# Value projection on the un-normalised residual, with the token's factor put on at the copy out; the routing norm likewise

**Profiler page.** The page is one execution under the profiler, slowest core; times in us unless marked ns, Lnnn a source line. Parts: engine busy times, 40 slices in busy tenths (PEclk is TensorE's granted clock), DMA queues, the critical chain, the costliest instruction groups (busy, mean ns, idle before and its releaser), DMA issues.

```text
span 1647.8 us, 23908 instructions
## 1 busy us (share of the span) xinstructions
PE 1613.0 (98%) x9544; PEld 1420.8 (86%) x9544; DVE 1280.3 (78%) x1103; ACT 1040.6 (63%) x914; POOL 15.6 (1%) x16
## 2 busy tenths in 40 slices
PE   7999989999899998999999999999999999999998
PEld 6999989999899997888888888888888888888887
DVE  5985763445697566987988987987987987987986
ACT  5545443544554625777777777777777777777774
POOL 0000100000000010000000000000000000000000
PEclk9999999999999997999999999999999999999999
DMA  8543545555354451999999999999999999999994
GB/s 291 166 150 131 173 133 182 180 194 187 124 159 145 137 179 60 366 367 338 366 367 339 365 366 338 365 365 338 366 366 338 365 366 338 365 366 339 364 366 177
DMA packets 182147, 452.56 MB, mean 275 GB/s; under 512 B 6992, under 2 KB 80720, under 8 KB 181968
## 3 DMA queue, kind: packets, MB, share of 16 engines
q1 hardware_dynamic: 182096, 451.82, 76.3%
HBM read 450.74 MB, written 1.05 MB: 274 GB/s over the span
## 4 chain that ended last, share of the span: by engine, by line
PE 97%; DVE 2%; ACT 0%; issue 0%; DMA 0%; DVEq 0%; ACTq 0%
PE bank L293 30%; PE bank L294 29%; PE bank L295 29%; PE bank L1347 2%; PE bank L1368 1%; PE bank L1389 1%; PE bank L1084 1%; DVE h_full L655 1%; PE bank L1201 1%; DVE rinv L645 0%; PE bank L1192 0%; PE bank L1185 0%; PE bank L1135 0%; DVE w_low L283 0%; PE bank L1184 0%; DVE h_low L650 0%
## 5 line engine op out<-in xcount | busy, mean ns | idle before, releaser
L283 DVE TENSOR_TENSOR w_low<-raw,w_high 128x2048 fp32r<-128x2048 f32 x427 | 959.0, 2292 | 129.3 <-ACT w_high L279 129.0
L279 ACT ACTIVATE w_high<-raw 128x2048 fp32r<-128x2048 f32 x427 | 803.3, 1918 | 134.1 <-DMA raw<-exp_w 132.2
L293 PE MATMUL bank<-w_high,hg_high 128*128 128x512 f32 x896 | 352.9, 394 | 0.7 <-issue 0.7
L294 PE MATMUL bank<-w_low,hg_high 128*128 128x512 f32 x896 | 350.1, 391 | 0.0
L295 PE MATMUL bank<-w_high,hg_low 128*128 128x512 f32 x896 | 350.0, 391 | 0.0
L293 PE MATMUL bank<-h_high,w_high 128*128 128x256 f32 x1056 | 301.9, 286 | 5.6 <-DVE h_low L650 4.8
L295 PE MATMUL bank<-h_high,w_low 128*128 128x256 f32 x1056 | 295.5, 280 | 0.0
L294 PE MATMUL bank<-h_low,w_high 128*128 128x256 f32 x1056 | 295.5, 280 | 0.0
L293 PEld LDWEIGHTS bank<-h_high,w_high 128*128 128x128 f32 x1056 | 201.1, 190 | 12.3 <-issue 10.7
L294 PEld LDWEIGHTS bank<-h_low,w_high 128*128 128x128 f32 x1056 | 199.8, 189 | 1.6 <-issue 1.4
L293 PEld LDWEIGHTS bank<-w_high,hg_high 128*128 128x128 f32 x896 | 168.9, 189 | 36.0 <-issue 0.9
(11 more groups left out here) (250 smaller groups left out, 1525.9 us busy)
## 6 DMA issues: line engine op xcount, KB each, us to landing
raw<-exp_w SPq DMA_DIRECT2D x336, 1024.0 KB, 5.1
raw<-w_in SPq DMA_DIRECT2D x42, 1024.0 KB, 5.2
raw<-ffn_w SPq DMA_DIRECT2D x33, 1024.0 KB, 5.3
raw<-w_out SPq DMA_DIRECT2D x8, 1024.0 KB, 5.0
raw<-w_br_attn SPq DMA_DIRECT2D x4, 1024.0 KB, 5.1
raw<-w_br_pool SPq DMA_DIRECT2D x2, 1024.0 KB, 4.7
raw<-w_br_conv SPq DMA_DIRECT2D x2, 1024.0 KB, 5.5
cst<-consts SPq DMA_DIRECT2D x1, 1280.0 KB, 13.5
```

The costliest lines, as they stand in the source:

```text
L279: nc.scalar.activation(wh[c % RING][:], raw[c % RING][:], ACT.Copy).then_inc(s["high_done"], 1)
L283: nc.vector.tensor_tensor(wl[c % RING][:], raw[c % RING][:], wh[c % RING][:].bitcast(F32), ALU.subtract).then_inc(s["split_done"], 1)
L293: pe.matmul(dst, lh, rh, start=start and i == 0, stop=False)
L294: pe.matmul(dst, lh, rl, start=False, stop=False)
```

**Timings so far.**

| what | value |
|---|---|
| time, median of 3 | 1642.52 us (1641.66 to 1648.16) |
| profiled execution | 1649.6 us, its span 1647.8 us |
| TensorE busy | 1613.0 us, 98% of the span |
| VectorE busy | 1280.3 us, 78% |
| ScalarE busy | 1040.6 us, 63% |
| DMA, mean | 275 GB/s over the span |

**Task.**

```python
def rms_norm(x, g):
    return x * lax.rsqrt(jnp.mean(x * x, axis=-1, keepdims=True) + EPS) * g

for l in range(2):
    h = rms_norm(x, g_mix[l])
    u = h @ w_in[l]                    # pool, conv, q, k, v, forget logits, gates
    y_pool = pool_mixer(u[..., POOL], ...)
    y_conv = conv_module(u[..., CONV], ...)      # GLU, 31 taps, LayerNorm, swish
    y_attn = forgetting_attention(u[..., Q], u[..., K], u[..., V], u[..., F] + b_forget[l], ...)
    merged = sum(sigmoid(gate_i + b_i) * (y_i @ w_br_i[l]))
    x = x + merged @ w_out[l]
    h = rms_norm(x, g_ffn[l])
    if l == 0:
        x = x + (silu(h @ w1) * (h @ w3)) @ w2
    else:
        logits = h @ router_w
        top_val, top_idx = lax.top_k(logits, 2)
        gates = softmax(top_val)       # on the two chosen experts
        x = x + sum(gates[e] * (silu(h @ w1[e]) * (h @ w3[e])) @ w2[e])
```

**Patch.** In each mixer the two value pieces come first and are multiplied with the residual scaled by its gain alone (high and low parts in the buffers of the branch outputs); the factor of a token, one over its root mean square, is put on when ScalarE copies the values out, where tokens lie on the partitions. The factor of a token is brought to that layout by two small products with a column of the identity. The norm itself stays, for the pieces that follow, and the forget logits go behind the second value piece. In the expert layer there is no norm of this kind any more: logits are made from the scaled residual, sums of squares are made with tokens on the partitions, and the factor goes on the logits and on the copies of the turned residual. The splits of the first three expert pieces move ahead of the routing, and the exponential of the gates moves behind the gather's copies. The first layer's small parameters are loaded in three parts, memsets go to GpSimd, and convolution, taps and LayerNorm sums move one or two pieces later.

```diff
-P_CONV, P_Q, P_K, P_V, P_POOL, P_GATE, P_BRPOOL, P_BRCONV, P_BRATTN, P_OUT = 0, 2, 4, 6, 8, 9, 21, 22, 23, 25
+P_V, P_CONV, P_Q, P_K, P_POOL, P_GATE, P_BRPOOL, P_BRCONV, P_BRATTN, P_OUT = 0, 2, 4, 6, 8, 9, 21, 22, 23, 25
-TAPS_AT = {4: 6, 5: 6, 6: 1, 7: 1, 8: 1, 9: 1, 10: 8, 11: 8, 12: 6, 13: 5, 14: 5, 15: 4}
-TAPS_AHEAD = {12: 2, 13: 3, 14: 2, 15: 3}
+TAPS_AT = {6: 6, 7: 6, 8: 1, 9: 1, 10: 2, 11: 2, 12: 6, 13: 5, 14: 5, 15: 4, 16: 5, 17: 4}
+TAPS_AHEAD = {12: 2, 13: 3, 14: 2, 15: 3, 16: 3, 17: 2}
...
         def _(act):
+            def x_scaled(nn, m):
+                x_ready(act, nn, m)
+                for k in (2 * m, 2 * m + 1):
+                    ins = nc.scalar.activation(yH[:, k, :], xT[:, k, :], ACT.Copy,
+                                               scale=A(nn // 2, (A_GMIX, A_GFFN)[nn % 2] + k))
+                ins.then_inc(s["xg_high"], 1)
+                squares(nn, m)
+                if nn < 3:
+                    return
+                for k in (2 * m, 2 * m + 1):
+                    ins = nc.scalar.activation(xgf[:, k, :], xT[:, k, :], ACT.Copy, scale=A(1, A_GFFN + k))
+                ins.then_inc(s["xg_full"], 1)
...
+                        for t in range(TT):
+                            v0 = 256 * (u - P_V)
+                            ins = nc.scalar.activation(vt[:, t, v0:v0 + 256],
+                                                       bank[(UNIT_BANK[u], 5)[t and u == P_V]][:, t * 256:t * 256 + 256],
+                                                       ACT.Copy, scale=rtok[:, t:t + 1])
...
+                else:
+                    for m in range(4):
+                        x_scaled(3, m)
+                        if m < 3:
+                            split_high(act, MOE0 + m)
...
             def experts():
-                norm(3)
-                split_high(act, MOE0)
-                split_high(act, MOE0 + 1)
...
+                act.wait_ge(s["norm_stats"], 4)
+                for t in range(TT):
+                    ins = nc.scalar.activation(root2[:, t:t + 1], bank[(3, 6)[t]][:, 0:1], ACT.Sqrt, bias=A(0, A_EPS),
+                                               scale=1.0 / D)
+                ins.then_inc(s["norm_root"], 1)
+                act.wait_ge(s["norm_step"], 4)
+                for f, (t, half_) in enumerate(GROUPS):
+                    act.wait_ge(s["xg_turned"], f + 1)
+                    nc.scalar.activation(htH[:, t, 512 * half_:512 * half_ + 512], bank[XG_BANKS[f]][:], ACT.Copy,
+                                         scale=rtok[:, t:t + 1]).then_inc(s["ht_high"], 1)
...
                 for g in range(4):
                     gather_out(g, 0)
+                act.wait_ge(s["r_lg"], 1)
+                nc.scalar.activation(wt[:, 1, :], wt[:, 0, :], ACT.Exp).then_inc(s["r_exp"], 1)
...
         def _(dve):
+            def x_scaled_low(nn, m):
+                dve.wait_ge(s["xg_high"], 4 * XG_TURN[nn] + m + 1)
+                for k in (2 * m, 2 * m + 1):
+                    ins = nc.vector.scalar_tensor_tensor(
+                        out=yL[:, k, :], in0=xT[:, k, :], scalar=A(nn // 2, (A_GMIX, A_GFFN)[nn % 2] + k),
+                        in1=yH[:, k, :].bitcast(F32), op0=ALU.mult, op1=ALU.subtract)
+                ins.then_inc(s["xg_low"], 1)
...
+            def ht_low(f):
+                t, half_ = GROUPS[f]
+                cols = slice(512 * half_, 512 * half_ + 512)
+                dve.wait_ge(s["ht_high"], f + 1)
+                nc.vector.scalar_tensor_tensor(out=htL[:, t, cols], in0=bank[XG_BANKS[f]][:], scalar=rtok[:, t:t + 1],
+                                               in1=htH[:, t, cols].bitcast(F32), op0=ALU.mult,
+                                               op1=ALU.subtract).then_inc(s["ht_low"], 1)
...
             def experts():
-                norm(3)
-                nc.vector.memset(permT[:].bitcast(F32), 0.0).then_inc(s["m_ptout"], 2)
-                nc.vector.memset(ysH[:].bitcast(F32), 0.0).then_inc(s["m_yhigh"], 2)
-                nc.vector.memset(ysL[:].bitcast(F32), 0.0).then_inc(s["m_ylow"], 2)
                 route()
-                split_low(dve, MOE0 + 2)
                 job_table()
...
             def mixer(l):
                 b = BASE[l]
-                pe.wait_ge(s["wf_low"], l + 1)
-                small_h(bank[3][:, S:2 * S], 0, 2 * l)
+                def values_first(H, L):
+                    dst = bank[0][:, 0:256], bank[5][:, 256:512]
+
+                    def part(t, ks):
+                        for k in ks:
+                            if k % 2 == 0:
+                                pe.wait_ge(s["xg_low"], 4 * XG_TURN[2 * l] + k // 2 + 1)
+                            at = slice(t * P, t * P + P)
+                            ins = products(pe, dst[t], [(yH[:, k, at], yL[:, k, at], H[:, k, :], L[:, k, :])],
+                                           start=k == 0, stop=k == KC - 1)
+                        return ins
+
+                    for t in range(TT):
+                        part(t, range(6))
+                    if l:
+                        for m in range(4):
+                            norm_stats(2, m)
+                    for t in range(TT):
+                        ins = part(t, range(6, KC))
+                    ins.then_inc(s["used"], 1)
+
+                def norm_column():
...
+                    pe.wait_ge(s["norm_step"], 2 * l + 1)
+                    for t in range(TT):
+                        ins = pe.matmul(bank[7][:, t:t + 1], rinv[:, t * P:t * P + P], ident[:, 0:1], start=True, stop=True)
+                    ins.then_inc(s["norm_row"], 1)
...
+                    if n == P_V + 1:
+                        pe.wait_ge(s["wf_low"], l + 1)
+                        small_h(bank[3][:, S:2 * S], 0, 2 * l)
...
             def experts():
-                small_h(bank[7][:, S:2 * S], 64, 3)
...
+                for k in range(6):
+                    logits(k)
+                for m in range(3):
+                    token_sums(m)
+                for f in range(2):
+                    pe.wait_ge(s["xg_full"], 2)
+                    turn_group(xgf, XG_BANKS[f], f, "xg_turned")
+                logits(6)
+                logits(7).then_inc(s["f_raw"], 1)
+                token_sums(3).then_inc(s["norm_stats"], 1)
+                for f in range(2, 4):
+                    pe.wait_ge(s["xg_full"], 4)
+                    turn_group(xgf, XG_BANKS[f], f, "xg_turned")
+                small_turn(7, 0, 3, "r_logits")
+                pe.wait_ge(s["norm_root"], 4)
+                for f in range(2):
+                    turn_group(xT, X_BANKS[f], f, "x_turned")
```

More of the change, by code:

```diff
@@ L79 @@
 UNITS = 37
-ACT_UNITS = [1, 6, 7, 8] + list(range(9, 21))
-DVE_UNITS = [0, 2, 3, 4, 5] + list(range(21, 37))
+ACT_UNITS = [0, 1, 3, 8] + list(range(9, 21))
+DVE_UNITS = [2, 4, 5, 6, 7] + list(range(21, 37))
 UNIT_PIECE = list(range(21)) + [21] * 4 + [22] * 4 + [23] * 2 + [24] * 2 + list(range(25, 29))
-UNIT_BANK = [0, 1, 2, 4, 5, 0, 1, 2, 5] + [u % 3 for u in range(9, UNITS)]
+UNIT_BANK = [0, 1, 2, 4, 5, 0, 1, 2, 4] + [u % 3 for u in range(9, UNITS)]
 UNIT_BEFORE = [max((v for v in range(u) if UNIT_BANK[v] == UNIT_BANK[u]), default=None) for u in range(UNITS)]
@@ L142, in trunk @@
         ones = sb("ones", [P, P])
-        warm = sb("warm", [P, 1])
+        misc = sb("misc", [P, 8])
+        warm, root2, rtok = misc[:, 0:1], misc[:, 2:4], misc[:, 4:6]
         f8 = rinv[0:8, S:2 * S]
@@ L173, in trunk @@
         qk = hf
+        xgf = gate[:, 0:8, :]
         qsq = gate[:, 20:24, :].rearrange("p a b -> p (a b)").rearrange("p (u n) -> p u n", u=2)
@@ L223, in trunk @@
         gslot = sb("gate_of_slot", [P, 1])
-        names = """const_in high_done split_done used
-            squares norm_stats norm_root norm_h h_high_done h_low_done norm_step
+        names = """const_in gains_in high_done split_done used
+            squares norm_stats norm_root norm_h h_high_done h_low_done norm_step norm_row norm_col xg_high xg_low xg_full
             f_logits f_soft nlf_zero rows_zero nlf_in consts_r head_rows bias_sum bias_high bias_low unit_part ln_taps unit_used_act unit_used_dve
@@ L312, in _ @@
                     if l == 0 and n == 1:
+                        sp.dma_start(par[:, 0, A_POOLW:], params[:, 0, A_POOLW:]).then_inc(s["par_in"], 16)
+                        sp.dma_start(par[:, 1, :], params[:, 1, :]).then_inc(s["par_in"], 16)
+                    if l == 0 and n == 2:
                         sp.dma_start(cst[:], consts).then_inc(s["const_in"], 16)
@@ L376, in _ @@
                                             ALU.add).then_inc(s["two_merged"], 1)
+            pool.wait_ge(s["unit_used_dve"], len(DVE_UNITS) + DVE_UNITS.index(33) + 1)
+            nc.gpsimd.memset(permT[:].bitcast(F32), 0.0).then_inc(s["m_ptout"], 2)
+            pool.wait_ge(s["m_ptout"], 2)
+            nc.gpsimd.memset(ysH[:].bitcast(F32), 0.0).then_inc(s["m_yhigh"], 2)
+            pool.wait_ge(s["m_yhigh"], 2)
```

(187 more changed lines are left out.)

96 lines of the change are left out of this document (46 added, 50 removed).

**Forecast.** TensorE, busy 98% of the span, was taken as the bound, so only its waits could be won: 5 us second mixer, 1 first mixer, 8 routing, together 14; 1642.5 - 14 = 1628.5 us, range 1621 to 1637.

**Outcome.** The edit cost 0.86% of the run time.

The changed kernel takes 1655.72 us (median of 7, 1653.60 to 1661.35); the kernel before took 1642.31 us beside it. The ratio is 1.0086, 95% interval 1.0069 to 1.0104: slower by 0.9%, where 14 us less were forecast.

A forecast was written before the change was run, and what follows sets the result against it.

The forecast's parts named there:

- Routing: Last residual to first expert product, 28.4 us: logits skip the norm, expert weights split earlier; 8 us won.
- the permutation: In the routing, adding up the rows' pieces: seen 11 us earlier, before about 3 us come back.
- First mixer: Norm wait goes, but first weight piece must still be split and scaled copies stand ahead of squares; 1 us won.
- Second mixer: At its start TensorE works on value pieces through the 4.75 us wait for the norm; 5 us won.
- The job table: In routing, it follows an exponential behind gather copies, the next weight split behind it; about 3 us back as TensorE wait.
- The rival that was named: Convolution, taps, layer norm no longer hide behind gate pieces; TensorE waits some 12 us per mixer: 1653 us; slower 0.05.

**Why the prediction was wrong.**

**The main cause.** The change is slower because of one place in VectorE's queue. At the end of the second mixer the subtraction that makes an expert weight's low part was put ahead of the scaled residual's low part and of the next residual sum. It waits for ScalarE's split of the same weight (1.8 us), which itself stands behind ScalarE's copies and squares of that step. The four residual sums so became a serial chain of steps of 9.0, 7.8 and 7.8 us, and the last sum came at 633.7 us where TensorE had finished its products at 621.0. In the changed code of VectorE (second layer; the first layer's branch is left out):

```python
for m in range(4):
    residual(33 + m)
    if m < 3:
        split_low(dve, MOE0 + m)      # waits for ScalarE's split of this expert piece
    x_scaled_low(3, m)                # the router logits wait for this
```

With those three subtractions moved later, and nothing else changed, the kernel took 1636.8 us instead of 1655.7, and the stretch from the mixer's last product to the first expert product 17.3 us instead of 38.1. Of these 20.8 us, 10.1 are the queue itself: the last residual sum came 2.6 us behind the mixer's last product instead of 12.7. The other 10.7 lie behind that sum, where the work is nearly the same and TensorE's clock is not (below).

**Routing, forecast as 8 us won: 9.7 us lost.** The forecast said that the router logits no longer wait for the norm and that the expert weights are split earlier, and added up the operations behind the last residual sum. It took that sum to come when TensorE's last piece allows it. This step failed: "split earlier" was counted as a gain, and the order of VectorE's queue, which the changed code shows, was not followed through. The last sum came 12.7 us behind the mixer's last product, where it had come at once in the kernel before; from the sum to the first expert product the change won 3.0 us (25.5 against 28.4). What was forecast behind that sum had the right mechanism: the permutation was to come 11 us earlier, and with the subtractions moved it was begun 9.5 us after the last sum, where it was begun 20.0 us after it before the change. Part of this difference of 10.5 us is the clock, 1.00 in that stretch against 0.83 before: in the kernel with all three edits, at 0.68, the permutation was begun 14.0 us after the sum.

**The clock made it dearer.** After the waits of 4.3 and 6.1 us TensorE's granted clock fell, to 0.57 of full speed on the mean from 634 to 659 us, against 1.00 in the run with the subtractions moved. Two executions with the same order of work from the last residual sum to the first expert product took 14.8 us at 1.00 and 23.0 us at 0.61, so about 8 us of what the move won behind the sum can be this clock. But the lower clock also came in the second of them, which has no wait over 0.7 us, so the wait alone doesn't explain it, and how much of the fall the queue brought on is not shown. Over the whole execution the mean clock was 0.983 to 0.986 in all seven runs of the change and 0.985 to 0.996 in the ten with the subtractions moved.

**First mixer, forecast as 1 us won: 3.6 us lost.** The forecast let the wait for the norm go and charged against it the split of the first weight piece and the scaled copies ahead of the squares. That these copies stand there had been seen; that the small Sqrt which loads ScalarE's table was left inside the first call of the squares, now behind the first copies, had not. The copy, as ScalarE's first operation of the program, drew a table load of 1.28 us after the residual had landed, and the Sqrt another. With the Sqrt put first, the first value product came at 17.26 us instead of 19.44. The second thing missed is that this product needs no norm, but its weight's split still stood behind the norm's root and reciprocal in both queues. With the split ahead of them it came at 14.49 us.

The Trainium skill, "ScalarE: Activation LUTs", section "What ACT_TABLE_LOAD costs", gives 1283 ns for a load and about 1380 ns more for a drain. The trace agrees with the load (1.28 us). It shows no drain: in the changed kernel's first mixer the next operation starts 0.01 us after each of the two loads ends.

**Second mixer, forecast as 5 us won: 1.9 us won.** The forecast had TensorE work on value pieces through the 4.75 us in which it had waited for the norm. That mechanism was right, and this wait is gone; the step that failed is that nothing was charged for what the new order waits for. What came back are a wait of 1.75 us for the scaled residual, behind a table load again, and one of 1.29 us before the convolution, whose weight ScalarE splits behind the norm's high parts. With the Sqrt ahead of the copies the stretch from the dense stage to the convolution was another 2.1 us shorter, at a clock of 1.00 instead of 0.96.

**The job table, forecast as 3 us given back: 1.4 us.** The forecast had the table wait for an exponential behind the gather's copies and the next split of a weight stand behind the table. The wait of TensorE before the fourth expert piece was there as described, 1.40 us long.

**The rival that was named.** The forecast's way to a slower kernel was that convolution, taps and layer norm, started two pieces later, keep TensorE waiting some 12 us in each mixer: 1653 us. TensorE's waits for VectorE in the branch products just behind layer norm are 0.9 us per mixer (1.8 us in two waits), not 12. That 1653 lies near the measured 1655.7 is chance.

With the subtractions moved, the Sqrt first and the first weight split ahead of the root, the kernel took 1629.05 us, 13.7 us less than the kernel before beside it. A gain of the 14 us that the forecast saw is there to be had, though not in its terms: in that kernel's trace the first mixer wins 2.9 us, the second mixer's start 4.3 and the routing, at the lower clock, 4.5, where 1, 5 and 8 were forecast; some of the rest can be the pace of products told at the end. What took it away is the order of other work in two queues, not the mathematics.

**What to carry to other kernels.**

Read each engine's queue as a line: an operation that was moved "earlier" stands ahead of all that follows it, and if its input comes late, they all wait, here a short subtraction that feeds the critical chain. Work ahead for a later stage belongs behind the critical operation of a step, and a step behind its own producer. When ScalarE's first operation of a stage changes, look where its table load goes: here 1.28 us each, behind the residual's landing instead of ahead of it.

**What the runs showed of the hardware.**

TensorE's products run at two paces at the same granted clock. In the dense stage the profiled execution of the kernel before issued 215 products in 25 us (the changed one 214), the three kernels with edits to the change 223, all at a clock of 1.00 and without a wait. First the kernel before, then the one with the low parts moved (windows view):

```profile
260.00:285.00 25.00, 25.00 (x215) 25.00 (x214) 12.78 (x8) 10.83 (x8) 0.00 (x0) 1.00 0.58 182
```

```profile
260.00:285.00 25.00, 25.00 (x223) 25.00 (x222) 14.76 (x10) 15.63 (x12) 0.00 (x0) 1.00 0.59 196
```

Over the stage this is some 6 us (170.5 us before and after the change against 164.2 in those three, from the first zeroing product to the last block). None of the edits touches that stage's products, and both paces also come within one execution: with the low parts moved, 173 products from 180 to 200 us and 179 from 260 to 280. What sets the pace stays open. The comparisons above by stretch leave the dense stage out; in the mixers differences of about 1 us can be this pace.

Nor was a long wait needed for the clock to fall: the routing ran at 1.00 with the low parts moved and at 0.63 in the kernel with all three edits, with the same order of work there and no wait over 1.3 us in either. What decides between them stays open too.
